# Gate rounds of a product-key expert layer: VectorE makes both low halves, GpSimd only gathers

## The chip, the cores and the metric

The kernel runs on one core of one Trainium2 chip. The metric is the device time of one execution, in microseconds (us). All engines of the core have their own instruction stream and meet only through semaphores. TensorE is called PE here, VectorE DVE, ScalarE ACT, GpSimd POOL, and SyncE SP.

## The reference

One layer of an encoder over 512 tokens with 1024 channels:

```python
h = _layer_norm(x, ln_in_g, ln_in_b)
z = h @ w_in[i]
mix = concat(pool_mixer(...), window_attention(...)) @ w_o[i]
h = _layer_norm(DEEPNORM_ALPHA * h + mix, ln1_g[i], ln1_b[i])
ffn = _peer(h, peer_wq[i], peer_subkeys[i], peer_u[i], peer_v[i])
gate = sigmoid(h @ ple_gate_w[i] + ple_gate_b[i])
ple = gate * (p[i] @ ple_w[i])
h = _layer_norm(DEEPNORM_ALPHA * h + ffn + ple, ln2_g[i], ln2_b[i])
```

`_peer` is what matters. It has 16384 experts, each one row of `peer_u` and one of `peer_v`. Every token takes 16 experts for each of 8 heads:

```python
cs, ci = lax.top_k(comb, K)          # K = 16, per token and head
idx = ia * PEER_NKEYS + ib           # expert = (ia, ib), 128 x 128
g = softmax(cs)
a = einsum('td,thkd->thk', x, u_tab[idx])
w = g * gelu(a)
out = einsum('thk,thkd->td', w, v_tab[idx])
```

## The kernel before, in words

The kernel computes most tokens (352 of 512) densely: `gelu(h U^T)` for all experts, times a gate matrix that is zero where an expert was not picked, times V. The experts come as 128 tiles of U and 128 of V, each 128 x 1024 numbers in fp32. The other 160 tokens are done sparsely: POOL gathers the picked rows of U (later of V) with indirect DMAs, and DVE takes one dot product for each gathered tile of 128 rows.

For precision each fp32 weight tile in `raw` is cut in two fp16 halves in `cut`: a high half made by ACT (`split_hi`, L1125) and a low half, which is the scaled tile minus the high half. A product then takes three matmuls (high x high, L810; activation's low half, L811; weight's low half, L812), eight of each for a tile of U. There are four slots of `cut` (RING = 4), and tiles are cut two ahead of their use (SPLIT_AHEAD = 2). Semaphore `hi_cut` counts high halves, `lo_cut` low halves, `tile_used` the tiles that PE has finished.

DVE's low half is one instruction, scale and subtract (`split_lo`, L1517). POOL's is a plain subtraction (`pool_low`, L672), so for a tile that POOL cuts ACT first scales `raw` in place (L1131) and then makes the high half (L1135): `scale_and_split_hi`.

The change lies in the **gate rounds**, `build_gates` on each engine. There are 24 rounds, q = 0 to 23. Round q multiplies U tiles 2q (even) and 2q + 1 (odd) of this stage and builds the gate matrix of 16 tokens. The streams of round q, in program order, tile numbers counted from the stage's first tile:

- PE: `columns` of tile 2q; `columns` of tile 2q + 1; `gate_products(q)`, 32 small matmuls into four banks (L1029, L1031), which wait for `onehot_done` of round q. Each bank counts `gates_prod`, and waits until ACT has emptied it of the round before.
- ACT: high half of tile 2q + 2; gelu of tile 2q; `stage(q + 1)`, a small copy that DVE's one-hots of the next round read; high half of tile 2q + 3; gelu of tile 2q + 1; `take_gates(q)`, four copies out of PSUM (L1396), each behind one bank of `gate_products(q)`. Only then does ACT come to the high half of tile 2q + 4.
- DVE: `onehots(q)`, two instructions (L1952, L1953); two dots (L1730); a wait for POOL's low half of tile 2q + 2; `split_lo` of tile 2q + 3.
- POOL: waits for `onehots(q)`, makes the low half of tile 2q + 2, issues two gathers (L680). A gather refills the slot of a dot of its own round and is read four rounds later.
- SP: loads tiles in pairs, a pair as soon as both tiles that stood in its place of `raw` have their low halves (L454), stores each gelu (L477) and, in every second round, a chunk of the gate matrix (L542).

Before the rounds stands the softmax stage (8 tiles), after them 8 tiles whose gelus are kept, and then the stages that multiply U and V tiles in turn.

Of the kernel before, what the change touches and what calls it, by code (L numbers as in the profile page):

```python
# [59 lines left out]
T_U = T_G + N_G  # L60
AREA = 21500
RING = 4
SPLIT_AHEAD = 2
# [11 lines left out]
U_TOPK = 32  # L75
U_SOFTMAX = 8
# [148 lines left out]
def at_least(eng, sem, value):  # L225

    if isinstance(value, int) and value <= 0:
        return
    eng.wait_ge(sem, value)


def layer(nc, tiles, u_rows, v_rows, x, ple_in, ple_w, norms, gate_b, small, pool_w, subkeys, alibi, ident, iota_oh, iota_k,
# [4 lines left out]
    with ExitStack() as ctx:  # L237
# [3 lines left out]
        def sem(name):  # L241
            return ctx.enter_context(nc.semaphore(name))
# [140 lines left out]
        def halves_of(t):  # L383

            return cut_end[t.n - T_END] if isinstance(t.n, int) and t.n >= T_END else cut[:, t.slot]

        def free_slot(eng, t):

            if not (isinstance(t.n, int) and t.n >= T_END):
                at_least(eng, tile_used, t.n - RING + 1)  # L390
# [12 lines left out]
        hi_cut, lo_cut, tile_used = sem("hi_cut"), sem("lo_cut"), sem("tile_used")  # L403
# [217 lines left out]
        def _(pool):  # L621
# [47 lines left out]
            def pool_low(t):  # L669
                pool.wait_ge(hi_cut, t.n + 1)  # L670
                pool.wait_ge(tile_used, t.n - RING + 1)
                nc.gpsimd.tensor_tensor(cut[:, t.slot, 1, :], raw[:, t.raw_slot, :], cut[:, t.slot, 0, :],  # L672
                                        ALU.subtract).then_inc(lo_cut, 1)

            def gather(n):

                table = u_rows if n < EXTRA + HK else v_rows
                ids = extra_id[:, n:n + 1] if n < EXTRA else expert_id[:, (n - EXTRA) % HK:(n - EXTRA) % HK + 1]
                at_least(pool, rows_used, row_before(n) + 1)
                nc.gpsimd.indirect_dma_start(  # L680
                    expert_rows[row_slot(n)], None, table,
                    bass.IndirectOffsetOnAxis(ap=ids, axis=0)
                ).then_inc(rows_in[row_slot(n)], 16)
# [27 lines left out]
                    pool.wait_ge(gated, TT)  # L711
                gather(n)
            for pair in range(U_GATES // 2):
                t = Tile(T_U + U_TOPK + U_SOFTMAX + 2 * pair + SPLIT_AHEAD)
                pool.wait_ge(onehot_done, pair + 1)
                pool.wait_ge(lo_cut, t.n)
                pool_low(t)
                for n in range(EARLY + ROW_RING + (SOFT_DOTS + 2 * pair if pair else 0), EARLY + ROW_RING + SOFT_DOTS + 2 * pair + 2):
                    gather(n)
            for n in range(EARLY + ROW_RING + SOFT_DOTS + U_GATES, EXTRA + 2 * HK):  # L720
# [393 lines left out]
        def _(act):  # L1114
            def arrived(t):

                if isinstance(t.n, int) and t.n >= T_PAIRS:
                    act.wait_ge(pair_in[t.pair % PAIR_RING], 16 * (t.pair // PAIR_RING + 1))
                else:
                    act.wait_ge(tile_in[t.slot], 16 * (t.round + 1))  # L1120

            def split_hi(t):
                arrived(t)
                free_slot(act, t)
                nc.scalar.activation(halves_of(t)[:, 0, :], raw[:, t.raw_slot, :], ACT.Copy,  # L1125
                                     scale=t.scale).then_inc(hi_cut, 1)

            def scale_and_split_hi(t, later=None):

                arrived(t)  # L1130
                nc.scalar.activation(raw[:, t.raw_slot, :], raw[:, t.raw_slot, :], ACT.Copy,  # L1131
                                     scale=S_W).then_inc(raw_scaled, 1)
                act.wait_ge(raw_scaled, t.n - POOL_FIRST + 1 if later is None else POOL_TILES + later + 1)
                act.wait_ge(tile_used, t.n - RING + 1)
                nc.scalar.activation(cut[:, t.slot, 0, :], raw[:, t.raw_slot, :], ACT.Copy).then_inc(hi_cut, 1)  # L1135
# [202 lines left out]
            def gelu(t, slot, group=None, used=None, kept=None):  # L1338
                act.wait_ge(tile_used, t.n + 1)
                dst = gelu_out[:, slot, :]  # L1340
                if kept is not None:
                    dst = gelu_kept[:, kept, :]
                elif group is not None:
                    at_least(act, gelu_stored[slot], 16 * group)
                else:
                    act.wait_ge(weight_done, used)
                nc.scalar.activation(dst[:, 0:TU], bank[:, 6 + slot % 2, 0:TU], ACT.Gelu,  # L1347
                                     scale=1 / (S_W * S_ACT)).then_inc(columns_out, 1)
# [17 lines left out]
            for j in range(U_SOFTMAX):  # L1366
                t = Tile(T_U + U_TOPK + j)
# [16 lines left out]
            def stage(q, b):  # L1384
                at_least(act, onehot_done, q - 1)
                nc.scalar.activation(staged[:, b],
                                     rows[:, :, bass.ds(BATCH * q, BATCH)].unsqueeze(3).to_broadcast([P, 4, BATCH, 2]),
                                     ACT.Copy).then_inc(staged_done, 1)
# [11 lines left out]
            def build_gates(it, last=False):  # L1400
                for s in range(2):
                    for j in range(4):
                        c = U_TOPK + U_SOFTMAX + 4 * s + j
                        t = Tile(T_U + c + 8 * it)
                        if j % 2 == 0:
                            scale_and_split_hi(t.plus(SPLIT_AHEAD), 4 * it + 2 * s + j // 2)
                        else:
                            split_hi(t.plus(SPLIT_AHEAD))
                        gelu(t, j, c // 4 + 2 * it)
                        if j % 2 == 0 and not (last and s == 1 and j == 2):  # L1410
                            stage(4 * it + 2 * s + j // 2 + 1, 1 - j // 2)
                        if j % 2:
                            take_gates(4 * it + 2 * s + j // 2, j // 2, s, it)
# [10 lines left out]
            for j in range(U_KEPT):  # L1424
                t = Tile(T_BOTH - U_KEPT + j)
# [85 lines left out]
        def _(dve):  # L1511
            own = Tally(dve, dve_own)

            def split_lo(t):
                dve.wait_ge(hi_cut, t.n + 1)
                free_slot(dve, t)
                nc.vector.scalar_tensor_tensor(out=halves_of(t)[:, 1, :], in0=raw[:, t.raw_slot, :], scalar=t.scale,  # L1517
                                               in1=halves_of(t)[:, 0, :], op0=ALU.mult,
                                               op1=ALU.subtract).then_inc(lo_cut, 1)
# [414 lines left out]
            def weigh_extra():  # L1934

                dve.wait_ge(extra_gelu, 1)
                own.link(nc.vector.tensor_tensor(extra_w, extra_w, extra_gate, ALU.mult))
                own.link(nc.vector.tensor_copy(rows[:, 2, TU:TD], extra_w))
                nc.vector.tensor_tensor(rows[:, 3, TU:TD], extra_w, rows[:, 2, TU:TD],
                                        ALU.subtract).then_inc(extra_done, 1)  # L1940

            def onehots(q, b):

                shape = [P, 2, BATCH, NKEY // 2, 2]
                pairs = lambda tile: tile.rearrange("p w t (n d) -> p w t n d", d=2)
                keys = iota_oh_sb[:].rearrange("p (n d) -> p n d", d=2).unsqueeze(1).unsqueeze(1).to_broadcast(shape)
                cols = [staged[:, b, w:w + 2].unsqueeze(3).to_broadcast(shape) for w in (0, 2)]
                dve.wait_ge(staged_done, q + 1)
                if q:
                    dve.wait_ge(onehot_done, q)  # L1950
                at_least(dve, gates_prod, 4 * q - 4)
                own.link(nc.vector.tensor_tensor(pairs(onehot[:, b:3:2 - b]), keys, cols[0], ALU.is_equal))  # L1952
                nc.vector.tensor_tensor(  # L1953
                    pairs(onehot_parts[:, b]),
                    onehot[:, 2].rearrange("p t (n d) -> p t n d", d=2).unsqueeze(1).to_broadcast(shape),
                    cols[1], ALU.mult).then_inc(onehot_done, 1)

            def build_gates(it):
                for s in range(2):
                    for j in range(4):  # L1960
                        c = U_TOPK + U_SOFTMAX + 4 * s + j
                        if j % 2 == 0:
                            onehots(4 * it + 2 * s + j // 2, j // 2)
                        dot(EARLY + SOFT_DOTS + 8 * it + 4 * s + j)
                        if j % 2:
                            t = Tile(T_U + c + SPLIT_AHEAD + 8 * it)
                            dve.wait_ge(lo_cut, t.n)
                            split_lo(t)
                    if it == 0 and s == 0:
                        weigh_extra()  # L1970
# [278 lines left out]
```

## Time and profile before

| | before |
|---|---|
| median of 3 runs | 1308.54 us (1307.8 to 1309.76) |
| the profiled execution, its own time | 1311.27 us |
| its span, first to last instruction | 1309.5 us |
| PE busy | 1277.6 us (98%) |
| DVE busy | 1135.1 us (87%) |
| ACT busy | 684.8 us (52%) |
| POOL busy | 695.0 us (53%) |
| granted clock, mean | 0.997 |

The profile shows one execution. Busy time is that of compute instructions; a PE that is shown busy may be waiting inside its pipeline, so for PE the start times of the matmuls say more than the busy share. The gate rounds take the span from about 443 to 659 us. Some 1.8 us of the profiled execution's time lie outside the span.

### The profile page before, as it was taken

Reading aid. Unit: us, or ns where it says so; the run is one execution under the profiler, and the core shown is the slowest. Engines: PE = TensorE matmul, PEld = TensorE weight load, DVE = VectorE, ACT = ScalarE, POOL = GpSimd, SP = SyncE. Lnnn points to the kernel's source line nnn. Section 1 sums busy time; section 2 is a strip of 40 time slices with the busy share of each in tenths; the row PEclk is TensorE's granted clock in tenths of the full one; section 3 lists DMA queues with packets and bytes.
Section 4 is the critical chain, followed back from the end, with each engine's and each line's share of the span. In section 5 each row is a group of like instructions: output and inputs, shape, how many; then the busy total and the mean of one; then the engine's idle time right before and its main releaser. Section 6 shows DMA issues by size and latency. Waiting matters only on the chain.

```text
span 1309.5 us, 22032 instructions
## 1 busy us (share of the span) xinstructions
PE 1277.6 (98%) x7713; PEld 714.9 (55%) x7713; DVE 1135.1 (87%) x2414; ACT 684.8 (52%) x962; POOL 695.0 (53%) x407
## 2 busy tenths in 40 slices
PE   6999999999999899999999999999999999999997
PEld 3554555545666677777765555555444444444444
DVE  8865488897999898988968889899898998989997
ACT  5652655457566788888844433434333343433342
POOL 3741233357775476676634656567674555545502
PEclk9999999999999999999999999999999999999999
DMA  7222422238999699999999999999999999999951
GB/s 303 98 97 81 129 81 81 97 121 302 323 327 360 212 396 421 392 400 396 406 397 399 359 371 365 374 377 414 397 388 406 406 405 403 406 406 404 405 203 65
DMA packets 115224, 404.92 MB, mean 309 GB/s; under 512 B 10832, under 2 KB 46800, under 8 KB 99536
## 3 DMA queue, kind: packets, MB, share of 16 engines
q1 hardware_dynamic: 73680, 253.07, 51.2%
q0 software_dynamic: 41472, 151.01, 29.8%
q8 instruction: 30, 0.49, 0.1%
q14 instruction: 42, 0.34, 0.1%
HBM read 358.96 MB, written 44.56 MB: 308 GB/s over the span
## 4 chain that ended last, share of the span: by engine, by line
PE 69%; DVE 17%; issue 7%; ACT 2%; DMA 2%; POOL 1%; DVEq 0%; SPq 0%; ACTq 0%; POOLq 0%
PE bank L822 32%; PE bank L810 9%; PE bank L812 9%; PE bank L811 9%; PE bank L1087 2%; DVE area L1763 2%; DVE area L1754 2%; DVE area L1756 2%; DMA raw<-tiles_dram 2%; PE bank L837 2%; PE bank L1029 2%; PE bank L1031 2%; DVE area L1760 1%; DVE area L1751 1%; DVE ple_gate L2017 1%
## 5 line engine op out<-in xcount | busy, mean ns | idle before, releaser
L822 PE MATMUL bank<-cut,area 128*128 128x512 f16 x2208 | 482.0, 379 | 2.2 <-DVE cut L1517 2.2
L810 PE MATMUL bank<-hT,cut 128*128 128x352 f16 (+1 forms) x1216 | 393.6, 324 | 7.6 <-POOL cut L672 5.7
L811 PE MATMUL bank<-hT,cut 128*128 128x352 f16 (+1 forms) x1216 | 393.5, 324 | 0.0
L812 PE MATMUL bank<-hT,cut 128*128 128x352 f16 (+1 forms) x1216 | 393.5, 324 | 0.0
L822 PEld LDWEIGHTS bank<-cut,area 128*128 128x128 f16 x2208 | 215.9, 98 | 259.2 <-DVE cut L1517 3.4
L1517 DVE SCALAR_TENSOR_TENSOR cut<-raw,cut 128x1024 f16<-128x1024 f32 x214 | 269.8, 1262 | 66.8 <-ACT cut L1125 41.8
L1125 ACT ACTIVATE cut<-raw 128x1024 f16<-128x1024 f32 x214 | 221.9, 1049 | 194.7 <-DMA raw<-tiles_dram 157.6
L672 POOL TENSOR_TENSOR cut<-raw,cut 128x1024 f16<-128x1024 f32 x76 | 161.8, 2138 | 171.4 <-DVE window_word L1769 83.8
L810 PEld LDWEIGHTS bank<-hT,cut 128*128 128x128 f16 x1216 | 119.2, 98 | 84.0 <-issue 4.0
L812 PEld LDWEIGHTS bank<-hT,cut 128*128 128x128 f16 x1216 | 119.2, 98 | 75.6
L811 PEld LDWEIGHTS bank<-hT,cut 128*128 128x128 f16 x1216 | 119.2, 98 | 74.4 <-issue 0.3
L680 POOL DMA_INDIRECT ple_sb<-v_rows_dram,expert_id x64 | 115.4, 1803 | 75.4 <-DVE ple_gate L2017 68.5
L1347 ACT ACTIVATE gelu_out<-bank 128x352 f32<-128x352 f32 x120 | 55.3, 461 | 184.2 <-PE bank L812 184.1
L680 POOL DMA_INDIRECT ple_sb<-u_rows_dram,expert_id x64 | 107.9, 1686 | 77.6 <-DVE dots L1730 37.8
L1438 ACT ACTIVATE area<-area 128x384 f16<-128x384 f32 x128 | 65.8, 514 | 69.5 <-DVE area L1989 69.4
L1135 ACT ACTIVATE cut<-raw 128x1024 f16<-128x1024 f32 x80 | 84.6, 1057 | 24.6 <-PE bank L822 21.6
L2010 DVE TENSOR_TENSOR area<-area 128x384 f16<-128x384 f32 x128 | 70.6, 551 | 24.3 <-ACT area L1438 24.2
L1396 ACT ACTIVATE area<-bank 128x512 f32<-128x512 f32 x96 | 90.7, 1105 | 1.0 <-PE bank L1031 1.0
L1131 ACT ACTIVATE raw<-raw 128x1024 f32<-128x1024 f32 x80 | 84.4, 1055 | 0.0
L2017 DVE SCALAR_TENSOR_TENSOR ple_gate<-ple_sb,sparse_w,ple_gate 128x1024 f32<-128x1024 f32 x64 | 81.8, 1278 | 1.3
L680 POOL DMA_INDIRECT area<-v_rows_dram,expert_id x32 | 51.9, 1621 | 48.1 <-DVE ple_gate L2017 42.8
L680 POOL DMA_INDIRECT norm_rows<-v_rows_dram,expert_id x32 | 53.7, 1677 | 40.7 <-DVE ple_gate L2017 37.2
(226 smaller groups left out, 1598.5 us busy)
## 6 DMA issues: line engine op xcount, KB each, us to landing
raw<-tiles_dram SPq DMA_DIRECT2D x105, 1024.0 KB, 13.1
raw<-tiles_dram SPq DMA_DIRECT2D x88, 512.0 KB, 3.7
gates_scratch<-area SPq DMA_DIRECT2D x12, 2048.0 KB, 9.5
area<-gates_scratch SPq DMA_DIRECT2D x31, 768.0 KB, 15.8
gelu_scratch<-gelu_out SPq DMA_DIRECT2D x88, 192.0 KB, 5.1
area<-gelu_scratch SPq DMA_DIRECT2D x22, 768.0 KB, 16.8
norm_rows<-norms_dram SPq DMA_DIRECT2D x3, 1024.0 KB, 6.8
hn<-x_dram SPq DMA_DIRECT2D x4, 512.0 KB, 5.1
```

Of the source, the lines that this page charges most:

```text
L672: nc.gpsimd.tensor_tensor(cut[:, t.slot, 1, :], raw[:, t.raw_slot, :], cut[:, t.slot, 0, :], ALU.subtract).then_inc(lo_cut, 1)
L680: nc.gpsimd.indirect_dma_start(expert_rows[row_slot(n)], None, table, bass.IndirectOffsetOnAxis(ap=ids, axis=0)).then_inc(rows_in[row_slot ...
L810: nc.tensor.matmul(dst, w[0], hT[:, 0, k, 0:width], start=(k == 0), stop=False)
L811: nc.tensor.matmul(dst, w[0], hT[:, 1, k, 0:width], start=False, stop=False)
L812: last = nc.tensor.matmul(dst, w[1], hT[:, 0, k, 0:width], start=False, stop=(k == KD - 1))
L822: mm = nc.tensor.matmul(bank[:, 2 * tt + h, :], lhs(a)[:, tt * P:(tt + 1) * P], cut[:, t.slot, b, h * HALF:(h + 1) * HALF], start=(first a ...
L1125: nc.scalar.activation(halves_of(t)[:, 0, :], raw[:, t.raw_slot, :], ACT.Copy, scale=t.scale).then_inc(hi_cut, 1)
L1131: nc.scalar.activation(raw[:, t.raw_slot, :], raw[:, t.raw_slot, :], ACT.Copy, scale=S_W).then_inc(raw_scaled, 1)
L1135: nc.scalar.activation(cut[:, t.slot, 0, :], raw[:, t.raw_slot, :], ACT.Copy).then_inc(hi_cut, 1)
L1396: nc.scalar.activation(gate_chunk[:, s, :, first:first + 4].rearrange("p n t -> p t n"), bank[:, four, :].rearrange("p (t n) -> p t n", t= ...
L1517: nc.vector.scalar_tensor_tensor(out=halves_of(t)[:, 1, :], in0=raw[:, t.raw_slot, :], scalar=t.scale, in1=halves_of(t)[:, 0, :], op0=ALU. ...
L2017: nc.vector.scalar_tensor_tensor(out=sparse_sum, in0=expert_rows[row_slot(n)], scalar=sparse_w[:, a:a + 1], in1=sparse_sum, op0=ALU.mult, ...
```

## The change

In the gate rounds the even tiles are treated as the odd ones. ACT makes their high half in one scaled step. DVE makes their low half with `split_lo`, placed ahead of `onehots` of the same round; the `split_lo` of the odd tile stays behind the dots, and no longer waits for `lo_cut` of another engine. POOL keeps its wait for `onehot_done` and its gathers, and no longer cuts.

```diff
             for pair in range(U_GATES // 2):
-                t = Tile(T_U + U_TOPK + U_SOFTMAX + 2 * pair + SPLIT_AHEAD)
                 pool.wait_ge(onehot_done, pair + 1)
-                pool.wait_ge(lo_cut, t.n)
-                pool_low(t)
                 for n in range(...):
                     gather(n)
...
                         t = Tile(T_U + c + 8 * it)
-                        if j % 2 == 0:
-                            scale_and_split_hi(t.plus(SPLIT_AHEAD), 4 * it + 2 * s + j // 2)
-                        else:
-                            split_hi(t.plus(SPLIT_AHEAD))
+                        split_hi(t.plus(SPLIT_AHEAD))
                         gelu(t, j, c // 4 + 2 * it)
...
                         c = U_TOPK + U_SOFTMAX + 4 * s + j
+                        t = Tile(T_U + c + SPLIT_AHEAD + 8 * it)
                         if j % 2 == 0:
+                            split_lo(t)
                             onehots(4 * it + 2 * s + j // 2, j // 2)
                         dot(EARLY + SOFT_DOTS + 8 * it + 4 * s + j)
                         if j % 2:
-                            t = Tile(T_U + c + SPLIT_AHEAD + 8 * it)
-                            dve.wait_ge(lo_cut, t.n)
                             split_lo(t)
```

## Rows read from the trace of the kernel before

**Rows 1.** The page: its span and its first part, busy time by engine.

```profile
span 1309.5 us, 22032 instructions
...
PE 1277.6 (98%) x7713; PEld 714.9 (55%) x7713; DVE 1135.1 (87%) x2414; ACT 684.8 (52%) x962; POOL 695.0 (53%) x407
```

**Rows 2.** The chain that ended last, 480 to 860 us, by line.

```profile
by line: PE bank L810 22.7%; PE bank L812 22.7%; PE bank L811 22.7%; PE bank L822 22.5%; PE bank L1031 4.7%; PE bank L1029 4.7%
```

**Rows 3.** Busy time by stretch; the last columns are clock, DMA share, GB/s.

```profile
443.00:480.00 37.00, 32.85 (x297) 23.63 (x298) 32.89 (x41) 26.04 (x36) 30.73 (x17) 1.00 0.91 338
...
560.00:600.00 40.00, 40.00 (x356) 28.86 (x354) 36.23 (x40) 34.76 (x46) 26.17 (x14) 1.00 1.02 403
```

**Rows 4.** Waits, 480 to 660 us: who waited for whom, us, times, longest.

```profile
ACT gelu_out L1347 <- PE bank L812: 25.6, 20, 1.5
DVE cut L1517 <- POOL cut L672: 17.3, 20, 0.9
```

**Rows 5.** Timeline of PE in one round: start, duration, idle before it.

```profile
558.60 0.22 PE L1029 MATMUL bank<-area,ple_gate 128*128 128x128 f16 x1
...
560.39 0.31 PE L810 MATMUL bank<-hT,cut 128*128 128x352 f16 x1
...
567.55 0.22 PE L1029 MATMUL bank<-area,ple_gate 128*128 128x128 f16 x1
```

**Rows 6.** Timeline of DVE in the same round.

```profile
558.41 1.23 DVE L1517 SCALAR_TENSOR_TENSOR cut<-raw,cut 128x1024 f16<-128x1024 f32 x1 [0.86 <-POOL cut L672]
559.56 2.28 DVE L1952 TENSOR_TENSOR ple_gate<-iota_oh_sb,area 128x4096 f16<-128x4096 f16 x1
...
564.09 1.22 DVE L1730 CUSTOM_DVE_ANT_0 ple_sb<-ple_sb,bank 128x1024 f32<-128x1024 f32 x1
...
565.24 1.22 DVE L1730 CUSTOM_DVE_ANT_0 ple_sb<-ple_sb,bank 128x1024 f32<-128x1024 f32 x1
...
567.40 1.23 DVE L1517 SCALAR_TENSOR_TENSOR cut<-raw,cut 128x1024 f16<-128x1024 f32 x1 [0.93 <-POOL cut L672]
```

**Rows 7.** Timeline of ACT in the same round.

```profile
559.25 3.80 ACT L1396 ACTIVATE area<-bank 128x512 f32<-128x512 f32 x4
562.82 1.09 ACT L1131 ACTIVATE raw<-raw 128x1024 f32<-128x1024 f32 x1
563.94 1.06 ACT L1135 ACTIVATE cut<-raw 128x1024 f16<-128x1024 f32 x1
...
567.75 0.46 ACT L1347 ACTIVATE gelu_out<-bank 128x352 f32<-128x352 f32 x1 [1.26 <-PE bank L812]
```

**Rows 8.** Timeline of POOL in the same round.

```profile
565.23 2.13 POOL L672 TENSOR_TENSOR cut<-raw,cut 128x1024 f16<-128x1024 f32 x1 [2.57 <-ACT cut L1135]
```

**Rows 9.** Timeline of DVE in round 0.

```profile
443.08 2.28 DVE L1952 TENSOR_TENSOR ple_gate<-iota_oh_sb,area 128x4096 f16<-128x4096 f16 x1
```

**Rows 10.** Timeline of PE in rounds 0 and 1.

```profile
447.84 0.22 PE L1029 MATMUL bank<-area,ple_gate 128*128 128x128 f16 x1 [0.86 <-DVE area L1953]
...
451.96 0.32 PE L810 MATMUL bank<-hT,cut 128*128 128x352 f16 x1 [2.18 <-POOL cut L672]
```

**Rows 11.** Timeline of ACT at the end of round 0.

```profile
448.48 3.70 ACT L1396 ACTIVATE area<-bank 128x512 f32<-128x512 f32 x4 [1.00 <-PE bank L1031]
451.99 1.05 ACT L1131 ACTIVATE raw<-raw 128x1024 f32<-128x1024 f32 x1
```

**Rows 12.** Timeline of PE: the gate matmuls of the last round, 23.

```profile
657.02 0.22 PE L1029 MATMUL bank<-area,ple_gate 128*128 128x128 f16 x1
```

**Rows 13.** Timeline of ACT behind round 23: the one-step high half.

```profile
661.16 1.05 ACT L1125 ACTIVATE cut<-raw 128x1024 f16<-128x1024 f32 x1
```

**Rows 14.** Timeline of DVE behind round 23.

```profile
662.24 1.22 DVE L1517 SCALAR_TENSOR_TENSOR cut<-raw,cut 128x1024 f16<-128x1024 f32 x1 [4.17 <-ACT cut L1125]
```

**Rows 15.** One line's instructions: duration in ns, least, median, largest.

```profile
L1952 DVE TENSOR_TENSOR ple_gate<-iota_oh_sb,area x24: 2282/2284/2293, 443.1 to 649.0; 128x4096 f16<-128x4096 f16 x24
```

**Rows 16.** The page's last part: tile loads by SP, KB each, us to landing.

```profile
raw<-tiles_dram SPq DMA_DIRECT2D x105, 1024.0 KB, 13.1
```

## The prediction

> **What bounds the kernel now.** I read the busy times first [rows 1]: PE is shown busy for 98% of the span, DVE for 87%, ACT and POOL for about half. That alone says that a microsecond in which PE stands still is a microsecond of the result, and that DVE is the engine that has little to give. Second, the chain of work that ended last, in the stretch that holds the gate rounds and what follows [rows 2]: it is made of PE's matmuls alone. So whatever moves the end of the gate rounds for PE moves the end of the kernel by the same amount; behind the rounds nothing is waiting for anything but PE and there is no slack to win it back.
>
> Third, the stretches [rows 3]. From 443 to 480 us PE was busy for 32.85 of 37 us, from 560 to 600 us all the time. The stage starts with a few stalls and then runs at PE's own pace. Fourth, the waits from 480 to 660 us [rows 4]: PE is in none of them. ACT waits 25.6 us in 20 rounds for PE, and DVE waits 17.3 us in 20 rounds, 0.9 us each, for POOL's low half. DVE's wait costs nothing as long as PE does not feel it.
>
> Fifth, one round in the timeline, which gives the pace. I call G(q) the start of the gate matmuls of round q. In the shown round they start at 558.60 and the next ones at 567.55: **8.95 us a round** [rows 5]. Of it the gate matmuls take 560.39 - 558.60 = 1.79 us and the two U tiles the other 7.16 us. DVE starts its low half at 558.41 and the next one at 567.40, with 0.93 us idle before it [rows 6]; so it works some 8.06 us a round. The one-hots of that round are over when the dots begin, 564.09, and PE needs them at 567.55: 3.5 us of slack.
>
> **The change, part by part.**
>
> *What is taken away.* ACT loses one in-place scaling a round, 563.94 - 562.82 = 1.12 us [rows 7]. POOL loses one subtraction of 2.13 us a round [rows 8], and its gathers go out earlier; they are read four rounds later, so this changes nothing for PE. Neither engine sets the pace (ACT still waits 1.26 us for PE before the odd gelu [rows 7]), so by themselves the two removals are worth nothing in the steady rounds. At the start they are worth something: PE waited 2.18 us for POOL's low half in round 1 [rows 10].
>
> *What is added.* One low half a round on DVE. Its price is the step from one start to the next, 559.56 - 558.41 = 1.15 us [rows 6]. DVE's own work then is 8.06 + 1.15 = 9.21 us, already 0.26 us more than PE's 8.95. If this were all, DVE would be the bound by a little.
>
> *Where it is put.* This is what decides. The new low half, of tile 2q + 2, stands ahead of the one-hots of the same round, and it waits for ACT's high half of that tile. ACT makes this high half only after the four copies of the gate matmuls of round q - 1. Queued behind the waiting instruction on DVE are both one-hot instructions of round q, and PE waits for these with the gate matmuls of round q. So G(q) hangs on G(q - 1) through ACT and DVE in series:
>
> - G to the first copy on ACT. Before, the copy usually waited for the gelu ahead of it. Round 0 shows it with ACT waiting: 448.48 - 447.84 = 0.64 us [rows 10, 11]. In the changed kernel PE stands between its tiles and the gate matmuls, so the gelu is over and this is the case that holds.
> - First copy to the next ACT instruction: 562.82 - 559.25 = 3.57 us [rows 7], or 451.99 - 448.48 = 3.51 us [rows 11]. I take 3.54.
> - The high half in one step to the low half on DVE: 662.24 - 661.16 = 1.08 us [rows 13, 14]. That DVE was idle there, as it will be here, makes this the nearest row.
> - The low half: 1.15 us, as above.
> - First one-hot instruction to the gate matmuls of PE, where PE waited for them: 447.84 - 443.08 = 4.76 us [rows 9, 10].
>
> The sum is 0.64 + 3.54 + 1.08 + 1.15 + 4.76 = **11.17 us a round**. It is longer than PE's 8.95 and DVE's 9.21, so it is the pace. DVE will wait about 2 us a round for the high half, and PE about 2.2 us a round for the one-hots.
>
> Why does this loop not bind before? There the one-hots stand behind the low half of an odd tile, and that one behind POOL's, and that one behind ACT's high half; but the tiles belong to the next round's cut. The chain from the copies of round q - 1 by POOL to the low half at 567.40 reaches only the one-hots of round q + 1. It is longer, and has two rounds to run: from 558.60 to the low half is 8.80 us, then 1.15 and 4.76 us, together 14.7 us against 2 x 8.95 = 17.9 us [rows 5, 6, 9, 10]. The old order took the long way with one more round of lead; the new one takes a shorter way with none.
>
> *Start and end.* In round 0 the high half is ready early, and only the low half's own 1.15 us come in: G(0) moves from 447.84 to 448.99. Then G(23) = 448.99 + 23 x 11.17 = 705.9 us, against 657.02 us before [rows 12]. This holds the gains at the start too, since all of the old stalls lie between those two old figures. Behind round 23 the streams are the same in both kernels: the next high half comes at G + 4.14, its low half is ready long before PE asks for it at G + 8.95. **The loss is 705.9 - 657.0 = 48.9 us.**
>
> *The other queues.* SP's tile loads wait for low halves. From the first one-hot instruction DVE works 4.53 us to the dots, 2 x 1.15 us in them and 1.23 us in the odd low half [rows 6], 8.06 us, of which 4.76 us lie before G(q). So the low half of tile 2q + 3 is ready at G(q) + 3.3, and frees the load of tiles 2q + 8 and 2q + 9. With 13.1 us to landing [rows 16] it is there at G(q) + 16.4, and ACT wants it at G(q + 2) + 4.2, which is G(q) + 26.5. It is hidden with 10 us to spare; a landing later than that would add its excess to the round. The DMA engines are busy all the time in these rounds, 403 GB/s [rows 3]; the same bytes over 11.17 us ask for about 323 GB/s, so this eases.
>
> *Bounds.* The high side takes the slowest figure for each step: 3.57 for the copies, the whole 1.23 us of a low half [rows 6], and the handover from ACT to POOL, 565.23 - 563.94 = 1.29 us, in place of 1.08 [rows 7, 8]: 11.49 us, or 56.2 us of loss. The low side takes the copies at 3.51 and lets the high half hand over with nothing on top of its 1.05 us: 11.11 us, or 47.5 us. Below that lies only what the traced round cannot show, an ACT that copies faster when PE is idle; I give it 0.25 us a round, 6 us in all.
>
> *A page against the row.* The one-hot instruction took 2282 to 2293 ns in all 24 rounds [rows 15], and POOL's subtraction lies beside the dots, not beside it [rows 6, 8]. So taking POOL's subtraction away makes no DVE instruction shorter. The Trainium skill, page "SBUF — State Buffer", section "SBUF: two separate sides", says that a VectorE instruction with two SBUF inputs and a GpSimd instruction that reads SBUF exclude each other by a lock. By that rule the change could give DVE time back; the trace shows no stretched instruction that it could come from, and so nothing is taken off the sum.
>
> **The rivals.**
>
> *Rival 1, only DVE's load counts.* The loop would not bind if ACT came to the high half early enough. Then DVE's 9.21 us is the pace: G(23) = 448.99 + 23 x 9.21 = 660.8, a loss of 3.8 us, 1312.3 us on the scale of the median. For it speaks that DVE is the fullest engine but PE; against it, that ACT's order has the copies ahead of the high half. 5%.
>
> *Rival 2, faster.* Both stalls of the start go (2.18 and 0.86 us [rows 10]) and the rounds keep PE's pace. This gives 3.0 us less, 1305.5 us. It decides only if the loop is under 8.95 us, so 2.2 us of my terms would have to be wrong, and DVE's 9.21 us too. 2%.
>
> *Rival 3, the clock drops.* PE would stand still for 2.2 us in every round. Here the granted clock was 1.00 through a stall of 2.18 us and a stretch with 4.15 of 37 us idle [rows 3, 10], but the trace has no long row of such stalls. At the lower level of 1.2 GHz the 8.95 us of matmuls would take 17.9 us, and 23 rounds about 206 us more: some 1515 us. 4%. The Trainium skill, page "TensorE: Matmul & The Clock Gate", section "HAM oscillation — how this bites in real kernels", describes kernels whose clock fell in each of their repeated waits; this would be that case, and the clock of 1.00 in round 1 speaks against it.
>
> *The change does not do what it says* has no room: the low half is moved by name in each stream.
>
> **How the numbers follow.** The sum is made against the profiled execution: 1311.27 + 48.9 = 1360.2 us. The median of the runs is 2.7 us lower, so I give 1308.54 + 48.9 = **1357.4 us**. The forecast has 88%, the rivals 5, 2 and 4%, and 1% is left for others. The range for 8 in 10: the bounds of the loop are 1356 and 1365 us, the faster copies make it 1350, and I widen both by about 5 us for handovers that no row shows: 1345 to 1369 us. It leaves out the rivals, 11 to 12% in all. Slower by over 0.2% (some 2.6 us, about what a measurement can tell from no change) are the forecast, the clock and rival 1: 96%. Within 0.2%: 2%. Faster: 2%.
>
> **What would show each step.** The start-to-start of the first gate matmul of a round should be about 11.2 us in place of 8.95, with PE waiting for L1953 about 2.2 us in each of 23 rounds. DVE's L1517 should wait for ACT's L1125 about 2 us, once a round, and never for POOL. The second part of the page should show PE's row below 9 between about 450 and 708 us, and the stages behind it shifted whole. Windows of equal work behind 710 us should be as long as before. The prediction is wrong if PE's gate matmuls do not wait (then ACT got to the high half in another order), if the pace is 9.2 us (rival 1), or if the granted clock is under 1.00 in the rounds (rival 3).

## The result, and the profile after

The changed kernel takes 1358.72 us (median of 6 runs, 1357.16 to 1363.57), the kernel before 1308.67 us on the same chip (6 runs, 1307.31 to 1309.76). The ratio is 1.0383, 95% interval 1.037 to 1.0395: 50 us slower. The span of its profiled execution is 1357.0 us, 47.5 us longer than that of the kernel before [rows 1]. The two differences are not the same because the profiled execution before took 1311.27 us, 2.6 us more than its median; the one after took 1358.78 us, as good as its median.

In the code of the changed kernel the lines have moved a little: the gate matmuls are L1026 and L1028, the one-hots L1946 and L1947, the low half L1511, ACT's high half L1122, its copies L1393 and its gelu L1344.

The page of the kernel after: busy time by engine, and PE, its granted clock and POOL in 40 slices.

```profile
PE 1291.4 (95%) x7713; PEld 719.3 (53%) x7713; DVE 1161.8 (86%) x2438; ACT 661.3 (49%) x938; POOL 606.6 (45%) x383
...
PE   6999999999999888888889999999999999999997
...
POOL 4742232457781511111112666566775653547402
PEclk9999999999999999999999999999999999999999
```

DVE has 24 instructions more, ACT and POOL have 24 fewer each. PE's row reads 8 in eight slices, and only there; they are the gate rounds, where POOL now has next to nothing to do. Both engines that were relieved became idler, and the kernel became slower.

One round in the timelines of the kernel after: PE's first gate matmuls of two rounds, then ACT, then DVE. The columns are start, duration, what ran, and in brackets the idle time before it and what ended it.

```profile
570.83 0.23 PE L1026 MATMUL bank<-area,ple_gate 128*128 128x128 f16 x1 [2.07 <-DVE area L1947]
...
582.00 0.23 PE L1026 MATMUL bank<-area,ple_gate 128*128 128x128 f16 x1 [2.05 <-DVE area L1947]
```

```profile
571.49 3.74 ACT L1393 ACTIVATE area<-bank 128x512 f32<-128x512 f32 x4 [2.22 <-PE bank L1028]
575.03 1.05 ACT L1122 ACTIVATE cut<-raw 128x1024 f16<-128x1024 f32 x1
```

```profile
566.09 2.29 DVE L1946 TENSOR_TENSOR ple_gate<-iota_oh_sb,area 128x4096 f16<-128x4096 f16 x1
...
572.92 1.22 DVE L1511 SCALAR_TENSOR_TENSOR cut<-raw,cut 128x1024 f16<-128x1024 f32 x1
576.12 1.23 DVE L1511 SCALAR_TENSOR_TENSOR cut<-raw,cut 128x1024 f16<-128x1024 f32 x1 [1.98 <-ACT cut L1122]
577.26 2.29 DVE L1946 TENSOR_TENSOR ple_gate<-iota_oh_sb,area 128x4096 f16<-128x4096 f16 x1
```

Read it as a circle. PE starts the gate matmuls at 570.83. ACT takes them from 571.49 and comes to the high half at 575.03. DVE, idle for 1.98 us, makes the low half of it at 576.12 and the one-hots at 577.26, for which PE's next gate matmuls, at 582.00, wait. From one-hots to one-hots it is 577.26 - 566.09 = 11.17 us, and from gate matmuls to gate matmuls 582.00 - 570.83 = 11.17 us, against 8.95 us before [rows 5].

The waits of the kernel after, 480 to 700 us, in which some 20 rounds lie (us in total, times, longest):

```profile
DVE cut L1511 <- ACT cut L1122: 39.6, 20, 2.0
...
ACT area L1393 <- PE bank L1028: 36.0, 20, 2.2
PE bank L1026 <- DVE area L1947: 32.9, 20, 2.1
```

Three engines wait for each other: over these 20 rounds DVE 2.0, ACT 1.8 and PE 1.6 us a round. Before, PE was in no wait between 480 and 660 us [rows 4]. The chain that ended last, from 480 to 700 us, has changed hands too; before it was PE alone [rows 2]:

```profile
by line: ACT area L1393 30.1%; DVE area L1947 20.9%; DVE ple_gate L1946 19.8%; issue 15.2%; ACT cut L1122 7.9%; PE bank L1026 3.6%; PE bank L1028 2.2%; DVE cut L1511 0.6%; ACTq L229 0.1%
```

The last gate matmuls start here:

```profile
704.97 0.23 PE L1026 MATMUL bank<-area,ple_gate 128*128 128x128 f16 x1 [2.08 <-DVE area L1947]
```

Before it was 657.02 [rows 12]. Up to this point the kernel has lost 47.95 us, and its whole span is 47.5 us longer: two smaller items behind the rounds, taken up below, nearly cancel.

### The profile page after: what moved, and what is told of

Its sections match the earlier page's. It is cut to its first block, busy times and chain, and to the rows that moved or that the text cites. A ratio compares the mean times of both kernels' runs of the same rounds, so it can differ in the third digit from the quotient of the medians.

```text
span 1357.0 us, 22007 instructions
## 1 busy us (share of the span) xinstructions
PE 1291.4 (95%) x7713; PEld 719.3 (53%) x7713; DVE 1161.8 (86%) x2438; ACT 661.3 (49%) x938; POOL 606.6 (45%) x383
## 4 chain that ended last, share of the span: by engine, by line
PE 47%; DVE 25%; ACT 9%; issue 9%; DMA 9%; POOL 1%; DVEq 0%; SPq 0%; ACTq 0%
PE bank L819 23%; ACT area L1393 6%; DMA area<-gelu_scratch 5%; PE bank L807 5%; PE bank L808 5%; PE bank L809 5%; DVE area L1947 4%; DVE ple_gate L1946 4%; DMA raw<-tiles_dram 3%; PE bank L1084 2%; DVE area L1757 2%; DVE area L1748 2%; ACT cut L1122 2%; DVE area L1750 2%; PE bank L834 2%
## 5 line engine op out<-in xcount | busy, mean ns | idle before, releaser
L819 PE MATMUL bank<-cut,area 128*128 128x512 f16 x2208 | 481.8, 379 | 0.2 <-DVE cut L1511 0.2
L1511 DVE SCALAR_TENSOR_TENSOR cut<-raw,cut 128x1024 f16<-128x1024 f32 x238 | 299.5, 1260 | 89.8 <-ACT cut L1122 88.3
L819 PEld LDWEIGHTS bank<-cut,area 128*128 128x128 f16 x2208 | 216.0, 98 | 257.0 <-DVE cut L1511 1.0
L1122 ACT ACTIVATE cut<-raw 128x1024 f16<-128x1024 f32 x238 | 247.0, 1050 | 184.6 <-DMA raw<-tiles_dram 147.7
L680 POOL DMA_INDIRECT ple_sb<-u_rows_dram,expert_id x64 | 86.7, 1355 | 176.6 <-DVE dots L1724 139.0
L672 POOL TENSOR_TENSOR cut<-raw,cut 128x1024 f16<-128x1024 f32 x52 | 110.6, 2140 | 118.1 <-DVE window_word L1763 83.9
L1344 ACT ACTIVATE gelu_out<-bank 128x352 f32<-128x352 f32 x120 | 55.7, 464 | 218.8 <-PE bank L809 218.7
L1393 ACT ACTIVATE area<-bank 128x512 f32<-128x512 f32 x96 | 90.0, 1096 | 42.9 <-PE bank L1028 42.9
L1026 PE MATMUL bank<-area,ple_gate 128*128 128x128 f16 x384 | 51.2, 233 | 39.2 <-DVE area L1947 39.2
L680 POOL DMA_INDIRECT area<-u_rows_dram,expert_id x32 | 43.0, 1344 | 77.1 <-DVE dots L1724 72.5
L680 POOL DMA_INDIRECT norm_rows<-u_rows_dram,expert_id x32 | 40.4, 1263 | 75.7 <-DVE dots L1724 71.6
L680 POOL DMA_INDIRECT area<-v_rows_dram,expert_id x32 | 54.9, 1716 | 40.5 <-DVE ple_gate L2011 35.2
```

The costliest lines, as they stand in the source:

```text
L680: nc.gpsimd.indirect_dma_start(expert_rows[row_slot(n)], None, table, bass.IndirectOffsetOnAxis(ap=ids, axis=0)).then_inc(rows_in[row_slot ...
L819: mm = nc.tensor.matmul(bank[:, 2 * tt + h, :], lhs(a)[:, tt * P:(tt + 1) * P], cut[:, t.slot, b, h * HALF:(h + 1) * HALF], start=(first a ...
L1393: nc.scalar.activation(gate_chunk[:, s, :, first:first + 4].rearrange("p n t -> p t n"), bank[:, four, :].rearrange("p (t n) -> p t n", t= ...
```

## The experiments

The theory to be tried: the time is set by a loop that closes once a round, PE's gate matmuls, ACT's copies, ACT's high half, DVE's low half, DVE's one-hots, PE's next gate matmuls. The rivals: the load of the added low half on DVE, wherever it stands; the place of the low half ahead of the one-hots, whatever ACT does; and what moved on GpSimd.

**The low half behind the one-hots.** Everything of the changed kernel is kept, two lines change places.

```diff
                         if j % 2 == 0:
-                            split_lo(t)
                             onehots(4 * it + 2 * s + j // 2, j // 2)
+                            split_lo(t)
```

> The changed kernel, but DVE makes the low half of the even tile behind the two one-hot instructions of its round instead of ahead of them. All instructions and their number are those of the changed kernel. Theory (a loop from the gate matmuls of one round over ScalarE's copies, the high half, the low half and the one-hots to the gate matmuls of the next, 11.17 us): the loop now has two rounds to run, (0.64 + 3.54 + 1.08 + 1.15 + 2.3 for the dots + 1.15 + 4.76) / 2 = 7.3 us a round, so it no longer binds; the pace is VectorE's own work, 9.21 us, the clock stays at 1.00 in the rounds, and the time is about 1311 us. Rival, the load: if it is the low half added to VectorE that costs the time, wherever it stands, the time stays near 1358 us. Rival, GpSimd: if the time went with GpSimd's part (its gathers at other times), it stays near 1358 us too.

Measured: 1311.7 us, 1.0018 of the kernel before (1.0008 to 1.0028). 47 of the 50 us are gone, with the same instructions on every engine, POOL's gathers among them. The rivals of load and of GpSimd fall as explanations of the 50 us. The timeline of DVE in this kernel:

```profile
559.73 2.28 DVE L1946 TENSOR_TENSOR ple_gate<-iota_oh_sb,area 128x4096 f16<-128x4096 f16 x1
562.05 2.29 DVE L1947 TENSOR_TENSOR area<-ple_gate,area 128x4096 f16<-128x4096 f16 x1
564.26 1.22 DVE L1511 SCALAR_TENSOR_TENSOR cut<-raw,cut 128x1024 f16<-128x1024 f32 x1
...
567.70 1.22 DVE L1511 SCALAR_TENSOR_TENSOR cut<-raw,cut 128x1024 f16<-128x1024 f32 x1
568.83 2.28 DVE L1946 TENSOR_TENSOR ple_gate<-iota_oh_sb,area 128x4096 f16<-128x4096 f16 x1
```

The round is 568.83 - 559.73 = 9.10 us, and DVE has no wait in it. I had expected 9.21.

**The high half ahead of the copies.** DVE keeps the order of the changed kernel; ACT makes the next even tile's high half before it empties the banks.

```diff
-                        split_hi(t.plus(SPLIT_AHEAD))
+                        if j % 2 or c == U_TOPK + U_SOFTMAX and it == 0:
+                            split_hi(t.plus(SPLIT_AHEAD))
                         gelu(t, j, c // 4 + 2 * it)
...
                         if j % 2:
+                            if not (last and s == 1 and j == 3):
+                                split_hi(t.plus(1 + SPLIT_AHEAD))
                             take_gates(4 * it + 2 * s + j // 2, j // 2, s, it)
```

> The changed kernel with VectorE's order untouched (low half ahead of the one-hots), but ScalarE makes the high half of the next even tile ahead of its four copies of the gate matmuls instead of behind them. The loop theory: VectorE no longer waits for the high half, the copies are off the loop, and the pace is VectorE's 9.21 us: about 1312 us. Rival, the place on VectorE alone: if a low half ahead of the one-hots were what costs, whatever ScalarE does, the time stays near 1358 us. Rival, ScalarE: copies that start 1 us later hold up the banks of the next gate matmuls; then TensorE waits in each round for them and the time is some 1320 to 1335 us.

Measured: 1312.12 us, ratio 1.0026 (1.0012 to 1.0039). Its DVE timeline:

```profile
560.34 2.36 DVE L1514 SCALAR_TENSOR_TENSOR cut<-raw,cut 128x1024 f16<-128x1024 f32 x2
562.61 2.28 DVE L1949 TENSOR_TENSOR ple_gate<-iota_oh_sb,area 128x4096 f16<-128x4096 f16 x1
...
571.71 2.29 DVE L1949 TENSOR_TENSOR ple_gate<-iota_oh_sb,area 128x4096 f16<-128x4096 f16 x1
```

Both low halves stand back to back ahead of the one-hots, the second of them with no wait, and the round is 9.10 us again. So a low half ahead of the one-hots does no harm if its high half comes in time. This takes out the rival of place alone: the loop is cut at ACT as well as at DVE. The rival named there for ScalarE does not show either: the first copy starts at 559.62, 1.37 us behind PE's gate matmuls at 558.25, where in the kernel of the first experiment it is 556.03 - 555.37 = 0.66 us, and PE keeps the 9.10 us.

**The scaling kept.** The change without its ACT part: ACT scales in place, then makes the high half; DVE subtracts.

```diff
-                        split_hi(t.plus(SPLIT_AHEAD))
+                        if j % 2 == 0:
+                            scale_and_split_hi(t.plus(SPLIT_AHEAD), 4 * it + 2 * s + j // 2)
+                        else:
+                            split_hi(t.plus(SPLIT_AHEAD))
...
                         if j % 2 == 0:
-                            split_lo(t)
+                            plain_lo(t)
```

> The changed kernel, but ScalarE keeps its in-place scaling of the even tile ahead of the high half, and VectorE's low half of it is the plain subtraction. The scaling step took 1.12 us in the kernel before. The loop theory: the step lies on the loop, so a round takes 11.17 + 1.1 = 12.27 us, 23 x 1.1 = 25 us more: about 1384 us. Rival, VectorE's load: its work is the same as in the changed kernel, so the time stays at 1359 us, and ScalarE, idle for 2 us twice a round there, hides the step.

Measured: 1385.63 us, ratio 1.0583 (1.0565 to 1.0601), 26.9 us more than the changed kernel where the loop theory said 25. In its timeline a plain round is 577.90 - 565.61 = 12.29 us between one-hots:

```profile
565.61 2.28 DVE L1949 TENSOR_TENSOR ple_gate<-iota_oh_sb,area 128x4096 f16<-128x4096 f16 x1
...
576.75 1.23 DVE L1522 TENSOR_TENSOR cut<-raw,cut 128x1024 f16<-128x1024 f32 x1 [3.10 <-ACT cut L1132]
577.90 2.28 DVE L1949 TENSOR_TENSOR ple_gate<-iota_oh_sb,area 128x4096 f16<-128x4096 f16 x1
```

The first to last one-hots are 727.2 - 442.1 = 285.1 us over 23 rounds, 12.40 us each; nine of the rounds took 12.5 to 12.7 us. Those are the rounds whose gate matmuls ran at the lower clock (below). It follows that the in-place scaling, which cost PE nothing in the steady rounds of the kernel before [rows 4], costs its whole duration once it lies on the loop; taking it away in the change was worth some 27 us, and hid a part of the loss.

**One copy cut short.** The other direction: ACT's fourth copy takes 128 of 512 columns.

```diff
-                    nc.scalar.activation(gate_chunk[:, s, :, first:first + 4].rearrange("p n t -> p t n"),
-                                         bank[:, four, :].rearrange("p (t n) -> p t n", t=4),
-                                         ACT.Copy).then_inc(gates_out, 1)
+                    t_count = 1 if four == 3 else 4
+                    nc.scalar.activation(
+                        gate_chunk[:, s, :, first:first + t_count].rearrange("p n t -> p t n"),
+                        bank[:, four, 0:t_count * P].rearrange("p (t n) -> p t n", t=t_count),
+                        ACT.Copy).then_inc(gates_out, 1)
```

> The changed kernel, but the fourth of ScalarE's four copies of gate matmuls in each round takes 1 token of its 4 (128 of 512 columns); the gates of the other three tokens are left out. Four copies took 3.54 us to the next instruction, 0.89 us each, so a quarter of one saves at most 3/4 of 0.89, 0.66 us. VectorE and TensorE do what they did. The loop theory: the copies lie on the loop, so a round takes 0.5 to 0.66 us less, 10.5 to 10.7 us, and the time falls by 11 to 15 us, to 1343.5 to 1347.5 us. Rival, VectorE's load or its place alone: its instructions and their order are the same, so the time stays at 1358.7 us.

Measured: 1343.48 us, ratio 1.026 (1.0224 to 1.0296): 15.2 us less than the changed kernel. ACT's timeline in it:

```profile
564.75 3.11 ACT L1394 ACTIVATE area<-bank 128x512 f32<-128x512 f32 x4 [1.57 <-PE bank L1028]
567.62 1.08 ACT L1122 ACTIVATE cut<-raw 128x1024 f16<-128x1024 f32 x1
...
575.28 3.10 ACT L1394 ACTIVATE area<-bank 128x512 f32<-128x512 f32 x4 [1.57 <-PE bank L1028]
```

The step from the first copy to the high half is 2.87 us in place of 3.54, and the round 575.28 - 564.75 = 10.53 us in place of 11.17: 0.67 us less on ACT, 0.64 us less in the round, though ACT stands idle for 1.6 us just ahead of these copies. An engine can stand idle in every round and still lie on the loop.

**One dot less.** What sets the 9.10 us of the first experiment? The kernel is that one, with this in `dot`:

```diff
+                if EARLY + SOFT_DOTS <= n < EARLY + SOFT_DOTS + U_GATES and (n - EARLY - SOFT_DOTS) % 2 == 0:
+                    nc.vector.memset(into, 0.0).then_inc(rows_used, 1)
+                    return
                 nc.vector.tensor_tensor_reduce(...)
```

> As the kernel with the low half behind the one-hots, and the first of the two dots of each gate round is left out (24 dots of 128 rows; their results are zero in the output). VectorE's work in a round is then 9.21 - 1.15 = 8.06 us. If VectorE's load sets the pace of that kernel, TensorE's 8.95 us is the pace here, some 0.26 us a round less, 6 us in all: about 1305 us. If something else sets it (TensorE itself, or the copies), this kernel takes the same time as that one.

Measured: 1304.97 us, ratio 0.9969 (0.9958 to 0.998). PE's first gate matmuls of rounds 0 and 23 start at 447.09 and 652.86, 205.77 us for 23 rounds or 8.95 us each, which is PE's own pace, and DVE waits again:

```profile
559.77 1.22 DVE L1511 SCALAR_TENSOR_TENSOR cut<-raw,cut 128x1024 f16<-128x1024 f32 x1 [0.64 <-ACT cut L1122]
...
568.70 1.23 DVE L1511 SCALAR_TENSOR_TENSOR cut<-raw,cut 128x1024 f16<-128x1024 f32 x1 [0.61 <-ACT cut L1122]
```

So the added low half does have a price as load, 9.10 - 8.95 = 0.15 us a round, once nothing worse is in the way. With the start of the stage the rounds of the first experiment took 655.48 - 445.63 = 209.85 us, 4.1 us more than these. That is a twelfth of what the loop costs. The medians of the two kernels differ by more, 6.7 us; the profiled executions show 3.1 us in their spans, and where the rest lies was not found out.

**Rounds 0 and 1 by DVE, the rest as before.** The kernel before lost time in its first rounds to POOL's low half [rows 10] while DVE had time to spare. POOL was late there because it was still issuing gathers: ACT's high half was ready at 441.83, and POOL began the subtraction at 449.76.

```diff
+DVE_ROUNDS = 2
...
-                pool.wait_ge(lo_cut, t.n)
-                pool_low(t)
+                if pair >= DVE_ROUNDS:
+                    pool.wait_ge(lo_cut, t.n)
+                    pool_low(t)
...
-                        if j % 2 == 0:
-                            scale_and_split_hi(t.plus(SPLIT_AHEAD), 4 * it + 2 * s + j // 2)
+                        if j % 2 == 0 and 4 * it + 2 * s + j // 2 >= DVE_ROUNDS:
+                            scale_and_split_hi(t.plus(SPLIT_AHEAD), 4 * it + 2 * s + j // 2 - DVE_ROUNDS)
...
                             onehots(4 * it + 2 * s + j // 2, j // 2)
+                            if 4 * it + 2 * s + j // 2 < DVE_ROUNDS:
+                                split_lo(Tile(T_U + c + SPLIT_AHEAD + 8 * it))
```

> The kernel before, with one edit: in rounds 0 and 1 alone the even tile has the one-step high half on ScalarE and its low half on VectorE, behind the one-hots; from round 2 on GpSimd cuts as before. In the kernel before TensorE stood still for 2.18 us and 0.88 us at the start of rounds 1 and 2 for GpSimd's low half, while VectorE was idle for 1.95 us in each. If those stalls are the only loss, both go and the pace stays 8.95 us: about 3 us less than the kernel before, 1305.7 us. If the stalls come back later (GpSimd late in round 2, or VectorE late with the one-hots), the time is that of the kernel before, 1308.7 us.

Measured: 1307.26 us against 1308.94, ratio 0.9983 (0.9972 to 0.9994). It is 0.17% faster than the kernel before; the medians differ by 1.7 us where I expected 3. The starts of PE's first gate matmuls and of the last round's:

```profile
445.93 0.22 PE L1031 MATMUL bank<-area,ple_gate 128*128 128x128 f16 x1 [0.86 <-DVE area L1955]
464.59 0.23 PE L1031 MATMUL bank<-area,ple_gate 128*128 128x128 f16 x1 [0.53 <-DVE area L1955]
...
652.92 0.22 PE L1031 MATMUL bank<-area,ple_gate 128*128 128x128 f16 x1
```

From the first to the last it is 206.99 us, against 657.02 - 447.84 = 209.18 before [rows 10, 12]: 2.2 us won. The 2.18 us stall is gone. What came back is 0.53 us in round 2, now for the one-hots, and 0.27 us at 466.82, for POOL's low half.

## Why the prediction was right

The median was forecast at 1357.4 us and came out at 1358.72. The loop was right and made nearly all of it. That the total fits so closely is luck in part: three items outside the rounds (0.9 us less, 1.7 us more, 2.0 us less) partly cancel, and the loss, forecast at 48.9 us, is 47.5 us by the spans of the two profiled executions and 50.0 us by the medians. Point by point:

**The loop, right in each term.** Between gate matmuls and first copy 571.49 - 570.83 = 0.66 us (0.64 said), copies 575.03 - 571.49 = 3.54 (3.54), high half to low half 576.12 - 575.03 = 1.09 (1.08), low half 577.26 - 576.12 = 1.14 (1.15), one-hots to gate matmuls 570.83 - 566.09 = 4.74 (4.76). The sum is 11.17 us, as forecast. From the first gate matmuls, at 448.11, to the last, at 704.97, it is 256.86 us, 11.17 us for each of 23 rounds. The three handovers among the terms had been read where the waiting engine had been idle, as it would be in the new loop, and not in the steady rounds of before; the copies and the low half are steps that steady rounds show as well. Four experiments bear the loop out: it disappears when cut at DVE or at ACT, and follows a term of ACT by 0.64 us of 0.67 down and by 1.1 us up.

**No slack behind the rounds, right.** The chain of PE's matmuls carried the delay to the end: from the last round's gate matmuls to the end of the span it is 652.0 us, and 652.5 us before. The tile loads stayed hidden as well; no compute engine waited for one between 480 and 700 us.

**Round 0, off by 0.9 us.** I had G(0) at 448.99; it was 448.11. The profiled execution of the kernel after came to the stage 0.9 us earlier: its odd tile of round 0 starts at 442.36, in the kernel before at 443.22. Single executions differ by that much: in the four traces with a low half ahead of the first one-hots G(0) lies between 446.87 and 448.51, in the four without between 445.63 and 447.84. The step of 1.15 us itself is there, since PE's wait before the first gate matmuls grew from 0.86 [rows 10] to 2.00 us.

**Behind the rounds, two items missed.** I had said that nothing else changes there. The stretch behind the last gate matmuls ran at half the clock:

```profile
706.00:709.50 3.50, 3.50 (x25) 2.51 (x23) 2.27 (x3) 3.50 (x5) 2.02 (x2) 0.51 0.29 58
```

In this row of busy time by stretch the third figure from the right is the clock. The first gelu behind the rounds came 712.20 - 704.97 = 7.23 us after G(23), in the kernel before 662.59 - 657.02 = 5.57 us: 1.7 us lost. Against it, PE's waits for DVE's low halves in the later stages (L822, now L819) were 2.2 us in the execution before, at 943 to 948 us, and 0.2 us after. 47.95 + 1.7 - 2.0 = 47.6 us, and the span grew by 47.5. Why the waits of the later stages became shorter was not tried.

**Rival 1, only DVE's load,** did not decide the result but is what comes next once the loop is cut. Its size was taken too high. I had added the step of a low half to 8.06 us and got 9.21; 9.10 us is what DVE needs with no waiting in the round. The 8.06 us count the last dot with its whole duration of 1.22 us, while the step from a dot to what follows it is 1.15 us; that is 0.07 of the 0.11 us. Against PE's 8.95 us the load costs 0.15 us a round and not 0.26.

**Rival 2, faster,** took the 0.86 us of rows 10 for a second stall that goes with POOL's low half. That row is PE's wait for the one-hots of round 0, and it is still there, 0.86 us at 445.93, in the kernel with two rounds by DVE. The second stall for POOL is another one, in round 2 of the kernel before:

```profile
461.97 0.32 PE L810 MATMUL bank<-hT,cut 128*128 128x352 f16 x1 [0.88 <-POOL cut L672]
```

The sum of the rival, 3.0 us, is hardly touched by it. In the chances, the forecast, the clock and rival 1 add up to 97%, where I wrote 96.

**Rival 3, the clock.** I had made a clock under 1.00 in the rounds a sign of this rival, and had expected 1.00 for the forecast. The clock did fall, in seven short stretches between 460 and 710 us, and still rival 3 was wrong in its price: the rounds took 11.07 to 11.21 us all the same. PE has 2.2 us to spare in each round, and a stretch at 1.2 GHz is paid out of them unless it falls behind the last round. PE's waits show the payment: ahead of the gate matmuls they are 2.0 to 2.1 us in 18 rounds and 0.3 to 0.4 us in six. One of the six, behind a slow stretch at 583 to 587 us:

```profile
593.15 0.23 PE L1026 MATMUL bank<-area,ple_gate 128*128 128x128 f16 x1 [0.37 <-DVE area L1947]
```

The rival had taken the drop for a lasting one.

## What to carry to other kernels

Before work is put on an engine, follow what the new instruction waits for back to the stage's own output, and count over how many rounds that chain closes. Freed time on idle engines and a few tenths of a microsecond more on the busiest one say little: the same 24 instructions, in a kernel with nothing else changed, cost 2.5 us or 50 us by one place in the program order. If a loop closes, it can be cut at either end, by the consumer (the instruction behind what others wait for) or by the producer (its input ahead of the work that depends on the stage's output). Take the loop's terms from rows in which the waiting engine was already idle.

## What the runs showed of the hardware

The longer PE stood still in each round, the lower was its mean granted clock. Busy time by stretch, 560 to 600 us, in the kernel with the fourth copy cut short (PE waits some 1.4 to 1.8 us a round), in the changed kernel (2.0 to 2.4 us in most) and in the kernel with the scaling kept (about 3.3 us); the clock is the third figure from the right:

```profile
560.00:600.00 40.00, 34.35 (x307) 24.22 (x306) 34.83 (x39) 22.96 (x34) 8.08 (x8) 1.00 0.91 345
```

```profile
560.00:600.00 40.00, 35.51 (x303) 24.89 (x301) 31.96 (x38) 25.90 (x35) 8.08 (x8) 0.96 0.88 328
```

```profile
560.00:600.00 40.00, 32.77 (x262) 24.00 (x260) 28.59 (x31) 25.65 (x34) 7.69 (x8) 0.90 0.78 292
```

In the changed kernel the mean of 0.96 is made of stretches at full and at half rate:

```profile
583.00:587.00 4.00, 4.00 (x29) 2.74 (x27) 2.31 (x6) 4.00 (x5) 2.02 (x2) 0.57 1.00 399
587.00:600.00 13.00, 12.63 (x105) 8.70 (x104) 10.69 (x12) 8.21 (x13) 2.02 (x2) 1.00 0.78 285
```

In the kernel with the scaling kept such a stretch now and then covered the gate matmuls. The nine rounds with a clock of 0.50 to 0.57 in the 1.7 us from the first gate matmul took 12.46 to 12.68 us, the other fourteen, at 0.62 to 1.00, 12.21 to 12.32 us. There the clock lies on the loop, because ACT's first copy waits for eight of these matmuls: it starts 558.77 - 557.82 = 0.95 us behind the first of them in a slow round, and 571.00 - 570.35 = 0.65 us in the next. The Trainium skill, page "TensorE: Matmul & The Clock Gate", section "HAM oscillation — how this bites in real kernels", tells of a kernel whose clock falls anew in each of its repeated waits. These traces agree in part: with waits of 2.0 us and more the clock fell again and again but not in every round, and with waits of 1.4 to 1.8 us it did not fall. They also show that the price can be near nothing, if the work that runs slower is not what the loop waits for. Why the clock fell in some rounds of the changed kernel and not in all was not looked into.

POOL's gathers took 0.94 and 1.08 us in the steady rounds of the changed kernel and 1.95 and 1.87 us in those of the kernel before, with the same number of rows. In the kernel before they ran beside DVE's low half and one-hots, after the change beside its second dot and low half. What DVE does beside them does not explain it alone: in the first experiment the second gather began at 559.54, the one-hots at 559.73, and it took 1.09 us. PE waited for the gathers of these rounds in neither kernel, so nothing of the time depends on it, and the cause was not tried.
